# Compressed-attention filler of a hybrid attention layer: order of its stages and number of its score tiles

### What is the reference?

```python
def block(args):                       # one block of 128 queries
    s = jnp.einsum('bgrqd,bgcd->bgrqc', qi, kc).astype(jnp.float32) * SCALE
    p_cmp = masked_softmax(s + bias, cmp_end[None, :] <= qpos[:, None])
    o_cmp = jnp.einsum('bgrqc,bgcd->bgrqd', p_cmp.astype(vc.dtype), vc)
    imp = jnp.einsum('bgrqc,cs->bgqs', p_cmp, overlap)
    imp = jnp.where(forced, FORCED_SCORE, jnp.where(valid, imp, -1.0))
    _, sel = lax.top_k(imp, n_sel)     # 16 blocks of 64 keys
    ...                                # o_slc over sel, o_win over the last 512 keys
    return jnp.stack([o_cmp, o_slc, o_win], axis=-2)
```

### What was edited?

The stages of the compressed branch become functions A to L, for a pair p or for a half grp. They are called in a fixed interleaved order, and pairs alternate between two score tiles: `sb` and a view of `xto`, the tile into which the next slot's input is loaded. `lsum` gets a column for each head. The generator yields after each A, after K, and after each of the last eight entries: 12 yields in place of 62. The load of the next slot's input moves from the start of the slot to behind the window. `n_stage` goes from 66 to 44.

```diff
-    lsum = AS.get([4], F32)
+    lsum = AS.get([8], F32)
...
-        if g + 1 < nslots:
-            P.dma("sync", xto[0], xo_v[g + 1], [], ["E0xt"])
...
         def cmp_gen(g=g, ncol=ncol, c_lo=c_lo, k_lo=k_lo, nk=nk, nch=nch):
+            sbB = xto[0][:, 0:512].rearrange("p (a b) -> p a b", a=2)
+            bufs = ((sb, "hTo"), (sbB, "E0xt"))
             P.dma("sync", vma[0], D["vmadd"][g], [], ["vma"])
-            for grp in range(2):
-                for pr in range(2):
-                    ...
-                    yield
-                    yield
-                    ...
+            def A(p):   # scores of a pair into bank 7
+                ...
+            def B(p):   # DVE: scale and bias, bank 7 -> sbp
+                grp, pr = p // 2, p % 2
+                sbp, sk = bufs[p % 2]
+                ...
+            def C(p):   # ACT: exponential and row sums
+                ...
+                    P.op("scalar", I.activation(sbp[:, rr, 0:ncol], sbp[:, rr, 0:ncol], AF.Exp, accum_out=lsum[:, h:h + 1]), [sk], [sk, "lsum"])
+            def Dd(p):  # POOL: bf16 copy to ebf; DVE: 1/sum, weighted sum into accp
+                ...
+            def E(grp):   # DVE: importance of the key blocks
+            def F(grp):   # DVE: the 16 largest
+            def G(grp):   # PE: transposes of ebf into bank 7
+            def H(grp):   # DVE: bank 7 -> eT
+            def Ii(grp):  # PE: value matmuls into bank 6
+            def J(_):     # DVE: onf from bank 6
+            def K(_):     # PE: transpose of the selection
+            def L(_):     # DVE: selection into QA
+            order = [(A, 0), (B, 0), (A, 1), (C, 0), (B, 1), (A, 2), (Dd, 0), (C, 1), (B, 2), (A, 3), (Dd, 1), (C, 2), (B, 3),
+                     (G, 0), (E, 0), (H, 0), (Dd, 2), (F, 0), (C, 3), (Ii, 0), (Dd, 3), (E, 1), (F, 1), (G, 1), (H, 1), (Ii, 1),
+                     (J, 0), (K, 0), (L, 0)]
+            for n_, (fn_, arg_) in enumerate(order):
+                fn_(arg_)
+                if fn_ in (A, K) or n_ >= len(order) - 8:
+                    yield
...
-        n_stage = 66
+        n_stage = 44
...
         attend(win_tiles, [[0, 1, 2, 3], [4, 5, 6, 7]], [3, 4], win_post, filler=cmpf, ..., drain=True, ...)
+        if g + 1 < nslots:
+            P.dma("sync", xto[0], xo_v[g + 1], [], ["E0xt"])
```

More of the change, by code:

```diff
@@ L766, in cmp_gen @@
         def cmp_gen(g=g, ncol=ncol, c_lo=c_lo, k_lo=k_lo, nk=nk, nch=nch):
+            sbB = xto[0][:, 0:512].rearrange("p (a b) -> p a b", a=2)
+            bufs = ((sb, "hTo"), (sbB, "E0xt"))
             P.dma("sync", vma[0], D["vmadd"][g], [], ["vma"])
-            for grp in range(2):
+            def A(p):
+                grp, pr = p // 2, p % 2
                 r0 = grp * 64
-                for pr in range(2):
[L771 to L774, removed]
-                    yield
-                    yield
[L777 to L806, removed]
@@ new lines, in A @@
+                for rr in range(2):
+                    h = grp * 4 + pr * 2 + rr
+                    P.mm(bankv(7)[:, rr * 256:rr * 256 + ncol], QA[r0:r0 + 64, h, :], KCc[r0:r0 + 64, 0:ncol], True, True,
+                         ["QAq", "KCc"], ["B7"])
+            def B(p):
+                grp, pr = p // 2, p % 2
+                sbp, sk = bufs[p % 2]
+                for rr in range(2):
+                    h = grp * 4 + pr * 2 + rr
+                    col0 = rr * 256
+                    if c_lo > 0:
+                        P.op("vector", I.tensor_scalar(sbp[:, rr, 0:c_lo], bankv(7)[:, col0:col0 + c_lo], SCALE, T31[:, h:h + 1], ALU.mult, ALU.add),
+                             ["B7", "T31", sk], [sk])
+                    P.op("vector", I.scalar_tensor_tensor(sbp[:, rr, c_lo:ncol], bankv(7)[:, col0 + c_lo:col0 + ncol], SCALE,
+                                                          BA[:, h, k_lo:k_lo + nk], ALU.mult, ALU.add), ["B7", "BA", sk], [sk])
@@ new lines, in C @@
+            def C(p):
+                grp, pr = p // 2, p % 2
+                sbp, sk = bufs[p % 2]
+                for rr in range(2):
+                    h = grp * 4 + pr * 2 + rr
+                    P.op("scalar", I.activation(sbp[:, rr, 0:ncol], sbp[:, rr, 0:ncol], AF.Exp, accum_out=lsum[:, h:h + 1]), [sk], [sk, "lsum"])
+            def Dd(p):
+                grp, pr = p // 2, p % 2
+                sbp, sk = bufs[p % 2]
+                h0 = grp * 4 + pr * 2
+                P.op("gpsimd", I.tensor_copy(ebf[:, pr * 2:pr * 2 + 2, 0:ncol], sbp[:, :, 0:ncol]), [sk, "ebf"], ["ebf"])
+                P.op("vector", I.tensor_scalar(rlc[:, h0:h0 + 2], lsum[:, h0:h0 + 2], 1e-30, None, ALU.max), ["lsum", "rlc"], ["rlc"])
+                P.op("vector", I.reciprocal(rlc[:, h0:h0 + 2], rlc[:, h0:h0 + 2]), ["rlc"], ["rlc"])
+                for rr in range(2):
+                    h = h0 + rr
+                    if pr == 0 and rr == 0:
+                        P.op("vector", I.tensor_scalar(accp[:, 1:1 + ncol], sbp[:, 0, 0:ncol], rlc[:, h:h + 1], None, ALU.mult), [sk, "rlc", "accp"], ["accp"])
+                    else:
+                        P.op("vector", I.scalar_tensor_tensor(accp[:, 1:1 + ncol], sbp[:, rr, 0:ncol], rlc[:, h:h + 1], accp[:, 1:1 + ncol], ALU.mult, ALU.add),
+                             [sk, "rlc", "accp"], ["accp"])
@@ L810, in cmp_gen @@
                 P.op("vector", I.tensor_tensor(imp, imp, vma[0][:, 64:128], ALU.add), ["imp", "vma"], ["imp"])
-                yield
+            def F(grp):
                 P.op("vector", I.max(m8[:, 0:8], imp), ["imp"], ["m8"])
@@ L816, in cmp_gen @@
                 P.op("vector", I.tensor_scalar(PN[:, pc0:pc0 + 64], imp, m8[:, 15:16], 1.0, ALU.is_ge, ALU.subtract), ["imp", "m8", "PN"], ["PN"])
-                yield
+            def G(grp):
                 for r in range(4):
@@ L821, in cmp_gen @@
                              ["ebf", "identb"], ["B7"])
-                yield
-                yield
+            def H(grp):
                 P.op("vector", I.tensor_copy(eT[:, :, 0:nch, :],
                                              bankv(7, BF16)[:, 0:1024].rearrange("p (r c t) -> p r c t", r=4, c=2)[:, :, 0:nch, :]), ["B7", "E0xn"], ["E0xn"])
-                yield
-                yield
+            def Ii(grp):
                 for r in range(4):
@@ L832, in cmp_gen @@
                              ["E0xn", "VCA"], ["B6"])
-                yield
[L834 to L846, removed]
+            def J(_):
+                P.op("vector", I.tensor_tensor(coef[:, 0, :], rlc, sig3[:, :, 0], ALU.mult), ["rlc", skey], ["coef"])
+                P.op("vector", I.tensor_tensor(onf, bankv(6)[:, 0:512].rearrange("p (h d) -> p h d", h=8),
+                                               coef[:, 0, :].rearrange("p (h o) -> p h o", o=1).broadcast_to([128, 8, 64]), ALU.mult),
+                     ["B6", "coef", "onf"], ["onf"])
@@ new lines, in K @@
+            def K(_):
+                P.tr(bankv(7, BF16)[:, 0:128], PN, identb, ["PN", "identb"], ["B7"])
+            def L(_):
+                P.op("vector", I.tensor_copy(QA[64:128, 0:4, :], bankv(7, BF16)[64:128, 0:128].rearrange("p (o t) -> p o t", o=1).broadcast_to([64, 4, 128])),
+                     ["B7"], ["QAp"])
+                P.op("vector", I.tensor_copy(QA[0:64, 4:8, :], bankv(7, BF16)[0:64, 0:128].rearrange("p (o t) -> p o t", o=1).broadcast_to([64, 4, 128])),
+                     ["B7"], ["QAp"])
```

### What does the profiler show before the change?

One profiled execution on the slowest core, in us unless ns is written; L12 is line 12 of the kernel. 1 busy time (PEld: TensorE's weight loads), 2 busy tenths in 40 slices (PEclk: granted clock), 3 DMA queues, 4 the chain that ended last, 5 costly groups with the idle time before them and its releaser, 6 DMA issues.

```text
span 2661.3 us, 47102 instructions; the slowest of 8 cores (2635.7 to 2661.3 us)
## 1 busy us (share of the span) xinstructions
PE 1808.4 (68%) x15014; PEld 1003.9 (38%) x15014; DVE 1114.4 (42%) x2492; ACT 1101.2 (41%) x2273; POOL 486.3 (18%) x503
## 2 busy tenths in 40 slices
PE   4888355134445665657676776772999997979797
PEld 2444241122333443434444444441444443434343
DVE  2333302356656665575547547441333314142331
ACT  3444011123344554656566666773652303021120
POOL 1000300122232322333134124130122000000000
PEclk9999665555566666667667767875999998989899
DMA  7121633221110111110110110105101425344443
GB/s 152 64 73 39 67 64 62 61 49 33 34 26 18 34 34 34 34 25 11 34 34 9 26 34 3 25 2 182 56 24 57 149 103 165 128 140 146 140 130 111
DMA packets 111247, 173.97 MB, mean 65 GB/s; under 512 B 26432, under 2 KB 77024, under 8 KB 110080
## 3 DMA queue, kind: packets, MB, share of 16 engines
q1 hardware_dynamic: 96160, 134.51, 16.4%
q0 software_dynamic: 14848, 36.44, 8.1%
HBM read 195.82 MB, written 36.70 MB: 87 GB/s over the span
## 4 chain that ended last, share of the span: by engine, by line
PE 49%; DVE 17%; issue 13%; ACT 9%; DMA 6%; POOL 2%; SPq 2%; DVEq 1%; ACTq 0%; POOLq 0%
PE bank L25 49%; DVE arena L25 17%; ACT arena L25 8%; POOL arena L25 2%; SPq L25 2%; DMA arena<-xo 2%; DMA arena<-wkv 1%; DVEq L153 1%; DMA ebs_w<-arena 1%; ACT L25 1%; DMA arena<-wf_bf 1%; DMA ebs_s<-arena 1%; DMA arena<-w1v 1%; DMA arena<-w1k 0%; DMA arena<-wmask 0%
## 5 line engine op out<-in xcount | busy, mean ns | idle before, releaser
L25 PE MATMUL bank<-arena 128*128 128x65 bf16 (+7 forms) x15014 | 1808.4, 290 | 835.8 <-DVE arena L25 523.0
L25 PEld LDWEIGHTS bank<-arena 128*128 128x128 bf16 (+1 forms) x15014 | 1003.9, 109 | 1639.7 <-issue 1136.2
L25 ACT ACTIVATE arena<-bank 128x512 bf16<-128x512 f32 (+2 forms) x1564 | 828.8, 646 | 875.4 <-PE bank L25 828.8
L25 POOL TENSOR_TENSOR arena<-arena 128x512 bf16<-128x512 bf16 (+2 forms) x322 | 379.9, 1195 | 1006.5 <-ACT arena L25 669.3
L25 ACT ACTIVATE arena<-arena 128x1024 bf16<-128x1024 f32 (+20 forms) x466 | 233.0, 502 | 588.5 <-DVE arena L25 488.9
L25 DVE TENSOR_TENSOR arena<-arena 128x512 bf16<-128x512 bf16 (+6 forms) x530 | 308.0, 591 | 386.2 <-ACT arena L25 334.0
L25 DVE TENSOR_TENSOR arena<-bank,arena 128x512 f32<-128x512 f32 (+2 forms) x258 | 209.0, 820 | 607.3 <-PE bank L25 564.9
L25 DVE SCALAR_TENSOR_TENSOR arena<-bank,arena 128x64 f32<-128x64 f32 (+3 forms) x512 | 184.3, 360 | 195.4 <-ACT arena L25 152.9
L25 DVE CAST arena<-bank 64x512 bf16<-64x512 f32 (+3 forms) x158 | 77.4, 509 | 107.0 <-PE bank L25 104.6
L25 DVE SCALAR_TENSOR_TENSOR arena<-arena 128x1024 bf16<-128x1024 f32 (+17 forms) x128 | 96.0, 750 | 46.0 <-ACT arena L25 34.7
L25 DVE TENSOR_SCALAR arena<-arena 128x2 f32<-128x2 f32 (+14 forms) x176 | 70.9, 403 | 87.8 <-ACT arena L25 81.4
(11 more groups left out here) (25 smaller groups left out, 103.7 us busy)
## 6 DMA issues: line engine op xcount, KB each, us to landing
arena<-wf_bf SPq DMA_DIRECT2D x256, 128.0 KB, 3.4
arena<-wf_bf SPq DMA_DIRECT2D x128, 256.0 KB, 4.0
arena<-xo SPq DMA_DIRECT2D x48, 512.0 KB, 3.5
arena<-xf SPq DMA_DIRECT2D x32, 512.0 KB, 3.6
wf_bf<-wf POOLq DMA_DIRECT2D x32, 512.0 KB, 8.1
out<-arena SPq DMA_DIRECT2D x16, 512.0 KB, 2.6
wg_bf<-wg POOLq DMA_DIRECT2D x8, 512.0 KB, 7.9
arena<-wg_bf SPq DMA_DIRECT2D x4, 1024.0 KB, 11.2
```

What stands on the lines that cost most here:

```text
L25: return lambda e: getattr(e, name)(*a, **kw)
```

### How fast was the old version?

| | |
|---|---|
| time, median of 2 runs | 2717.53 us (2675.57 to 2759.49) |
| the profiled execution: its own time | 2662.83 us |
| its span on the slowest core (others from 2635.7) | 2661.3 us |
| PE busy | 1808.4 us (68%) |
| DVE busy | 1114.4 us (42%) |
| ACT busy | 1101.2 us (41%) |
| POOL busy | 486.3 us (18%) |
| shares of the chain that ended last | PE 49%, DVE 17%, issue 13%, ACT 9%, DMA 6% |

### What was expected?

The prediction took waits between engines, with no engine full, to bound the attention stage. About 180 us of drain would go and 160 us of stalls come back, net about -20 us: 2685 us, within 2590 to 2775.

### What happened to the run time?

New time over old: 0.9905, so faster.

The changed kernel takes 0.9905 of the time before, 95% interval 0.988 to 0.993: about 25 us less. (The ratio leaves out runs in which one die's clock was held lower; the plain medians, 2638.49 us after and 2686.6 us before, contain such runs.)

A forecast was written before the change was run, and what follows sets the result against it.

The forecast's parts named there:

- The stage is bound by waits between engines, not by a full engine: Attention stage: no engine is full; its slots are bound by waits between engines.
- The change leaves 17 steps, one of them with twelve stages: Compressed branch's generator: the change needs 17 steps, offered from slot 1 on; one step holds twelve stages.
- A drained step costs 0.5 us: Generator steps left after FoX and window run with nothing beside them, put at 0.5 us each.
- 180 us go: Drain over all slots: 363 steps, about 180 us, nearly all of which goes.
- a stall of 10 us a slot brings 160 us back: Branch work pressed into 17 groups stalls each slot 10 us, more in late ones: 16 x 10 = 160 us.
- a stall of 16 us a slot: Strongest opposing case: stall of 16 us a slot, time 2760 us; slower by over 2% had chance 0.26.
- Slots 9 to 14 were read as 89 us: Slot times from mask loads: 89 us each for slots 9 to 14, groups explaining 57 and leaving 32.
- Early slots gain, late slots lose: Across the attention slots: early ones gain, late ones, which drained little, lose; net about -20 us.
- Late slots lose because the branch is pressed into FoX: VectorE's branch work pressed into 17 groups, about 9 us, stalls 10 us a slot, more in late slots.
- ScalarE and VectorE blocking each other over the row sums and both tiles: Opposing case's mechanism: mutual blocking through shared row sums and both score tiles, 16 us a slot, time 2760 us.
- The moved load costs nothing: Next slot's input load can start once the second score tile is free, well ahead of its reader, costing nothing.
- VectorE's work, 20 to 25 us a slot: VectorE's work stays, 20 to 25 us a slot; a pair's two weighted sums alone take 1.10 and 0.98 us.

### Why the time came out as forecast, for a reason that was partly wrong

The changed kernel takes 0.9905 (0.988 to 0.993) of the time before, about 25 us less; the forecast was 20 us less, within a range that held. The main cause is the interleaved order of the branch's stages over two score tiles. With the same 46 steps but the old serial order, one tile and the load in its old place, the kernel took 1.0179 (1.0135 to 1.0222) of before. At 46 steps the order with its second tile is thus worth 2.7% of the time before; the smaller number of steps alone loses 1.8%. With nearly the old number of steps (63 against 67) the new order took 0.9863 (0.9797 to 0.9928), so the cut in steps gained nothing that can be told from noise.

The table shows where the time went. Two rows of VectorE divide a slot: the one that normalises FoX's output, and the start of the next slot's norm, behind the window and the drain. Sums over slots 0 to 14 of one execution each, medians of four cores, us:

| kernel | steps drained | slot's start to FoX's output | from there to the norm | rest of the slot |
|---|---|---|---|---|
| before: old order, 67 steps | 358 | 540.9 | 328.7 | 331.0 |
| the change: interleaved, 46 steps | 135 | 597.3 | 234.0 | 330.5 |
| old order, one tile, 46 steps | 135 | 663.0 | 240.6 | 332.8 |
| interleaved, 17 steps | 5 | 738.4 | 171.3 | 330.6 |
| interleaved, 63 steps | 307 | 535.4 | 282.7 | 330.1 |

With fewer steps the stretch with the drain shrinks and FoX grows. Against the kernel before, the old order at 46 steps takes 88 us out of the drain and puts 122 us into FoX; the new order takes out 95 and puts in 56.

- *The stage is bound by waits between engines, not by a full engine.* Right. All engines' busy times over the whole span are the same before and after to within 1.4% (TensorE 1808.4 and 1808.3 us), and the time fell all the same.
- *The change leaves 17 steps, one of them with twelve stages.* Wrong: a misreading. The loop yields after every one of the 29 stages and once more after twelve of them; with the tail that is 46 steps, where 67 were before. A kernel with 17 steps took 1.0216 (1.0179 to 1.0253) of before. The forecast of a gain thus belongs to a kernel that in truth loses 2.2%; that its number fits the one that was made is luck.
- *A drained step costs 0.5 us, so 180 us go, and a stall of 10 us a slot brings 160 us back.* The two terms are of the right kind, and can be checked on the kernel with 17 steps, for which they were meant. From its drain 157 us went, 0.45 us for each of 353 steps; into FoX 197 us came, 13 us a slot. The stall is the term that was too small, and the net is a loss of 40 us in these slots. The change as made drained 223 steps fewer: 95 us went and 56 came back.
- *The sum.* The terms and the forecast do not meet: 20 us less than the 2717.5 us before is 2697 and not 2685, and a stall of 16 us a slot, 256 us less the 180, would give 2794 and not 2760. Slots 9 to 14 were read as 89 us from a load that runs ahead of its slot; by the gate exponential they took 95, so 38 us of a late slot, not 32, lay outside the groups.
- *Early slots gain, late slots lose.* Right in kind. Slots 0 to 11 gave 49 us, slots 12 to 14 took 10 back.
- *Late slots lose because the branch is pressed into FoX.* Shown, by changing the number of steps alone: slot 13 took 110.1, 103.8 and 95.4 us with 17, 46 and 63 steps. Beyond what FoX and window can hold it turns: 92 steps took 102.6 us, because the branch then ends last again. Over slots 0 to 14 on core 3 TensorE stood idle 524, 454 and 450 us with 17, 46 and 63 steps. From 46 to 63 it is thus mostly TensorE's busy time that fell, from 717 us at a mean granted clock of 0.66 to 698 us at 0.69.
- *What the order does.* It was put down only as a hazard: ScalarE and VectorE blocking each other over the row sums and both tiles. The runs show the opposite. Over slots 0 to 14 on core 3, at 46 steps, ScalarE waited 77 us for VectorE ahead of the branch's exponentials with the serial order and 19 us with the interleaved one. With 17 steps, where up to twelve stages follow each other in one step, the interleaved order too waited 72 us. The waits are measured; the reading of them is ours: when a pair's stages are called one after the other, each engine reaches a stage whose input is just being made, and the FoX work queued behind it waits too, while between stages of two pairs there is time for the input to be made. Of the 63 us by which these slots are shorter on that core, 44 are TensorE's idle time (498 and 454 us) and 19 its busy time (736 us at a mean granted clock of 0.63, and 717 us at 0.66); what the clock would have done without the shorter waits was not measured by itself. Nor were the order and the second tile tried apart.
- *The moved load costs nothing.* Nearly right: VectorE waited 12.5 us for it on one core, the slowest of that execution, and 0.7 and 1.7 us on two others. Taking these waits away by issuing the weight conversions later left the time at 0.9888 (0.9822 to 0.9954): up to FoX's output the slots then took some 10 us more, and in one of them GpSimd's work slowed VectorE.
- *VectorE's work, 20 to 25 us a slot.* Near: in slot 9 the branch's rows on VectorE add up to about 20 us before and after. But the two weighted sums that it was sized from were stretched rows: the trace before shows them at 1.10 and 0.98 us in slot 9, and at 0.29 and 0.38 us in the second half of the same slot. In the first place they took 0.30 and 0.38 us after the change. Before, then after:

```profile
1175.80 0.29 DVE L25 TENSOR_SCALAR arena<-arena 128x159 f32<-128x159 f32 x1
1176.21 0.38 DVE L25 SCALAR_TENSOR_TENSOR arena<-arena 128x159 f32<-128x159 f32 x1
```

```profile
1110.77 0.30 DVE L25 TENSOR_SCALAR arena<-arena 128x159 f32<-128x159 f32 x1
1111.19 0.38 DVE L25 SCALAR_TENSOR_TENSOR arena<-arena 128x159 f32<-128x159 f32 x1
```

### What carries over to other kernels?

A filler that is advanced step by step between the pieces of a main loop has two settings, the order of its stages and the number of its steps, and they are to be tried apart. Stages of independent items should alternate, so that no engine reaches a stage whose input is just being made. The number of steps moves time between the main loop, which fewer steps stall, and the drain behind it, which more steps lengthen; what leaves the one is paid for in the other, in part or with more than was saved, so both are read from the trace. Here the alternating order was worth 2.7% at 46 steps, and 17, 46, 63 and 92 steps gave 1.0216, 0.9905, 0.9863 and about 1 (a single run). Before a sum is made on the number of yields, they are counted in the file as it stands after the change: a diff shows a line that happens to match as kept, though it belongs to a new loop.

### What did the runs show of the hardware?

One VectorE instruction of one shape has several durations in these traces, and they go with what GpSimd does meanwhile. The weighted sum of 128x159 f32 took 1.10 us at 1150.60 before the change, where GpSimd ran from 1150.55 to 1152.61, and 0.30 us at 1110.77 after it, where GpSimd stood idle from 1110.37 to 1111.25. The trace before also has it at 0.29 us, at 1175.80, where GpSimd stood idle from 1175.27 to 1177.85. The 95-column one went from 0.77 to 4.78 us when GpSimd issued three transfers and had work queued behind them.

The Trainium skill, page "Trainium Architecture — The Big Picture", section "What this means for kernel authors", says that on the engines' side of SBUF only the port pair shared by VectorE and GpSimd contends, and that it is an exclusive lock, not a split of bandwidth. These rows fit that: the stretched instructions ran beside a busy GpSimd, and the short ones in its gaps. They do not by themselves tell a lock from a split of bandwidth.
